# Last quarter of the modulation loaded before the second weight halves, in the opening of a two-layer hybrid encoder kernel

## What was changed

The last quarter of the modulation is loaded ahead of the second weight halves. Three small tables move to ScalarE's queue, and their products on TensorE to its wait for the first h; they go to another bank, from which ScalarE, not VectorE, copies them. GpSimd splits the fourth and fifth tile's first halves later, and starts the second halves only when six blocks of h are done. ScalarE scales the last quarter's rows ahead of blocks 4 and 5 and rounds the second weight halves after them. VectorE takes one row block of the next quarter before it reads the sums of quarters 1 and 2.

```diff
@@ -213,7 +213,7 @@
         s_ident = sem("ident_done")
         s_c0, s_const = sem("consts_filled"), sem("consts_done")
         s_crow, s_cT = sem("c_loaded"), sem("c_transposed")
-        s_rows, s_small = sem("rows_loaded"), sem("small_loaded")
+        s_rows, s_small, s_tab = sem("rows_loaded"), sem("small_loaded"), sem("tables_loaded")
         s_xrow = [sem(f"x_loaded{t}") for t in range(PAIRS)]
         s_xsq = sem("x_squared")
         s_rT, s_cols, s_cact = sem("rows_transposed"), sem("cols_done"), sem("silu_c_done")
@@ -225,7 +225,7 @@
         s_adam, s_mod = sem("ada_summed"), sem("mod_done")
         s_gsl, s_gsu, s_gsm = sem2("gate_slab_loaded"), sem2("gate_slab_used"), sem("gate_summed")
         s_bndc, s_bndw = sem("band_copied"), sem("band_written")
-        s_ds, s_ea0 = sem("dskip_spread"), sem("exp_a_log")
+        s_ds, s_dsc, s_ea0 = sem("dskip_spread"), sem("dskip_copied"), sem("exp_a_log")
         s_sq, s_sum, s_stat = sem("square_done"), sem("squares_added"), sem("stat_product")
 
         s_glog, s_gseed, s_gread = sem("group_log"), sem("group_seed"), sem("group_mean_read")
@@ -343,7 +343,7 @@
 
         gate_slab = [xbc[:, 2 * i:2 * i + 2, :].rearrange("p a b -> p (a b)") for i in range(2)]
         gate_acc = xbc[:, 4:6, :].rearrange("p a b -> p (a b)")
-        N_ROWS, N_SMALL = 6 + 1, 3 + 1 + 2 + 1
+        N_ROWS, N_SMALL, N_TAB = 6 + 1, 2 + 1 + 1, 1 + 2
 
 
         @block.sync
@@ -396,15 +396,13 @@
             wide(0)
             quarter(1)
             quarter(2)
+            quarter(3)
             wide(1)
-            quarter(3)
-            with nc.allow_non_contiguous_dma("three tables of 32 values"):
-                for i, src in enumerate((dt_bias, a_log, d_skip)):
+            with nc.allow_non_contiguous_dma("two tables of 32 values"):
+                for i, src in enumerate((dt_bias, a_log)):
                     sp.dma_start(hpar[:, i, :], src.rearrange("l h -> h l")).then_inc(s_small, 16)
             sp.dma_start(sm[:, 0:DEPTH, :], attn_sinks.unsqueeze(0).broadcast_to([P, DEPTH, HEADS])
                          ).then_inc(s_small, 16)
-            sp.dma_start(stage_rel, rel_bias).then_inc(s_small, 16)
-            sp.dma_start(stage_hot, onehot).then_inc(s_small, 16)
             sp.dma_start(icnt[:, :, :], inv_count.unsqueeze(0).broadcast_to([P, BT_, 16])).then_inc(s_small, 16)
             def section(l, first, n, w, col, after_two=None):
                 for j in range(0, n // 2):
@@ -582,10 +580,14 @@
 
             for l in range(DEPTH):
                 if l == 0:
-                    for u, b in WIDE:
+                    for u, b in WIDE[:3]:
                         split_half(l, u, b, 0)
+                    pool.wait_ge(s_h, 2)
+                    split_half(l, *WIDE[3], 0)
                     add_products(1)
+                    split_half(l, *WIDE[4], 0)
                     add_products(2)
+                    pool.wait_ge(s_h, 6)
                     for u, b in WIDE:
                         split_half(l, u, b, 1)
                     add_products(3)
@@ -749,11 +751,11 @@
                 mm(psB[:, half * SEQ:half * SEQ + FOLD], sel[:, :], folded[:, half, :]).then_inc(s_adam, 1)
 
             def small_tables():
-                pe.wait_ge(s_small, 16 * N_SMALL)
-                mm(psC1[0:HEADS, 0:BANDW], stage_rel, stage_hot)
+                pe.wait_ge(s_tab, 16 * N_TAB)
+                mm(psA_halves[1][0:HEADS, 0:BANDW], stage_rel, stage_hot)
                 for i in range(KT):
                     for e in range(2):
-                        last = mm(psC1[e * 64:(e + 1) * 64, 256 + 2 * i:258 + 2 * i],
+                        last = mm(psA_halves[1][e * 64:(e + 1) * 64, 256 + 2 * i:258 + 2 * i],
                                   ident[0:SH, 2 * i + e:2 * i + e + 1].broadcast_to([SH, 64]), hpar[:, 2, :])
                 last.then_inc(s_ds, 1)
 
@@ -784,13 +786,15 @@
             pe.wait_ge(s_cols, 2)
             pe.wait_ge(s_xc, 2)
             pe.wait_ge(s_xca, 2)
+            small_tables()
             for q in range(QUARTERS):
                 for i in range(5):
                     if q < QUARTERS - 1 and i == 3:
                         quarter_sums(q + 1)
+                    if (q, i) == (0, 3):
+                        pe.wait_ge(s_bndc, 1)
+                        pe.wait_ge(s_dsc, 1)
                     wide_part(i, 2 * q, 2 * q + 2)
-                if q == 2:
-                    small_tables()
 
             def scores(l, p):
                 pe.wait_ge(s_nm, l * PAIRS + p)
@@ -1091,6 +1095,10 @@
             f(sm[:, 4, 4:5], eps[:, 0:1], ACT.Sqrt)
             for t in range(PAIRS):
                 x_square(t)
+            with nc.allow_non_contiguous_dma("a table of 32 values"):
+                act.dma_start(hpar[:, 2, :], d_skip.rearrange("l h -> h l")).then_inc(s_tab, 16)
+            act.dma_start(stage_rel, rel_bias).then_inc(s_tab, 16)
+            act.dma_start(stage_hot, onehot).then_inc(s_tab, 16)
             seed(rms, 1)
 
             def x_out():
@@ -1126,14 +1134,18 @@
             h_high(0, 1)
             w_hi_half(0, 2, 0, 0)
             products(1)
+            act.wait_ge(s_ds, 1)
+            f(stage_band, psA_halves[1][0:HEADS, 0:BANDW], ACT.Copy).then_inc(s_bndc, 1)
+            f(dskip[:, :, :], psA_halves[1][:, 256:256 + 2 * KT].rearrange("p (i l) -> p l i", l=DEPTH), ACT.Copy
+              ).then_inc(s_dsc, 1)
             products(2)
             h_high(0, 2)
             h_high(0, 3)
+            products(3)
+            h_high(0, 4)
+            h_high(0, 5)
             for u, b in WIDE:
                 w_hi_half(0, u, b, 1)
-            h_high(0, 4)
-            h_high(0, 5)
-            products(3)
             w_hi_part(0, 2, 1)
             h_high(0, 6)
             h_high(0, 7)
@@ -1439,9 +1451,14 @@
             mean_square(rms, s_xsq, PAIRS, sm[:, 4])
             root_of(rms, 1)
             use_rows(0, ((2, 4), (3, 5), (4, 6), (5, 7)))
+            def rows_of(q):
+                return tuple((k - OWN[q], k) for k in range(OWN[q], KT))
+
             for q in range(QUARTERS):
                 if q == 0:
                     dve.wait_ge(s_cols, 2)
+                elif q < QUARTERS - 1:
+                    use_rows(q + 1, rows_of(q + 1)[:1])
                 quarter_mod(q)
                 if q == 0:
                     dve.wait_ge(rms[3], 1)
@@ -1452,10 +1469,9 @@
                 h_low(0, 2 * q)
                 h_low(0, 2 * q + 1)
                 if q < QUARTERS - 1:
-                    use_rows(q + 1, tuple((k - OWN[q + 1], k) for k in range(OWN[q + 1], KT)))
-            dve.wait_ge(s_ds, 1)
-            nc.vector.tensor_copy(stage_band, psC1[0:HEADS, 0:BANDW]).then_inc(s_bndc, 1)
-            nc.vector.tensor_copy(dskip[:, :, :], psC1[:, 256:256 + 2 * KT].rearrange("p (i l) -> p l i", l=DEPTH))
+                    use_rows(q + 1, rows_of(q + 1)[min(q, 1):])
+            dve.wait_ge(s_small, 16 * N_SMALL)
+            dve.wait_ge(s_dsc, 1)
             for l in range(DEPTH):
                 nc.vector.tensor_copy(sink[:, l, :].rearrange("p (e i) -> p e i", e=2),
                                       sm[:, l, :].rearrange("p (i e) -> p e i", e=2))
```

## What the kernel has to compute

```python
def _layer(x, mod, ...):
    shift, scale, gate = jnp.split(mod, 3, axis=-1)
    h = _rmsnorm(x, norm_w) * (1.0 + scale[:, None]) + shift[:, None]
    proj = h @ w_in
    ...   # attention with banded bias, pooling, SSD with d_skip; merged by gates
    return x + gate[:, None] * (merged @ w_out)

c_act = jax.nn.silu(c)
for l in range(DEPTH):
    mod = c_act @ w_ada[l] + b_ada[l]
    x = _layer(x, mod, ...)
return _rmsnorm(x, final_norm_w)
```

## The kernel as it stood

| | |
|---|---|
| median of 3 runs | 1149.72 us (1149.33 to 1151.75) |
| the profiled execution | 1150.65 us, span 1148.9 us |
| TensorE busy | 1127.0 us (98%) |
| VectorE, ScalarE, GpSimd busy | 57%, 46%, 48% |
| TensorE busy and granted clock, 45 to 50 us | 3.95 of 5 us, 1.00 |
| TensorE busy and granted clock, 50 to 60 us | 10.00 of 10 us, 0.83 |
| DMA share, 12 to 40 us | 1.10 (all engines busy throughout) |
| DMA share, 45 to 50 us | 0.49 |

### Its profile

How to read it: one execution, slowest core, us unless ns; L and a number is a source line. 1 busy time by engine, 2 the same in 40 slices (tenths; PEclk the granted TensorE clock), 3 DMA queues, 4 the chain that set the end, 5 groups by cost and what they waited for, 6 DMA issues and landing times.

```text
span 1148.9 us, 15398 instructions
## 1 busy us (share of the span) xinstructions
PE 1127.0 (98%) x5930; PEld 929.1 (81%) x5930; DVE 653.6 (57%) x804; ACT 525.2 (46%) x908; POOL 557.1 (48%) x404
## 2 busy tenths in 40 slices
PE   6999999999999999999999999999999999999997
PEld 5678888888888887888898788888788888788886
DVE  5707456569887555537460635665988854132275
ACT  5445266655445523223542535666545553232333
POOL 5534544445445455545813363444445544455541
PEclk7999999999999999999999999999999999999999
DMA  9655423335443455744313463224443523333332
GB/s 322 200 114 182 149 71 92 89 106 134 109 114 89 137 156 161 224 147 120 85 37 99 143 200 93 74 75 125 117 122 77 137 64 105 97 110 93 92 100 84
DMA packets 217226, 139.23 MB, mean 121 GB/s; under 512 B 11929, under 2 KB 207553, under 8 KB 217153
## 3 DMA queue, kind: packets, MB, share of 16 engines
q1 hardware_dynamic: 216504, 137.59, 41.5%
q10 hardware_dynamic: 648, 0.66, 0.2%
HBM read 135.08 MB, written 2.62 MB: 120 GB/s over the span
## 4 chain that ended last, share of the span: by engine, by line
PE 92%; POOL 3%; DVE 2%; ACT 1%; DMA 1%; issue 0%; SPq 0%; DVEq 0%; ACTq 0%
PE main L628 79%; PE psC L628 4%; PE psA L628 4%; PE psB L628 3%; POOL w_lo L554 3%; DVE psC L1380 1%; DMA zs<-in_w_ada 1%; PE psB L834 1%; PE psB L814 1%; DVE h_lo L1426 0%; ACT w_hi L1023 0%; PE psC L843 0%; ACT h_hi L1023 0%; SPq L369 0%; DVE tmp L1380 0%
## 5 line engine op out<-in xcount | busy, mean ns | idle before, releaser
L554 POOL TENSOR_TENSOR w_lo<-raw,w_hi 128x512 fp32r<-128x512 f32 x344 | 507.6, 1497 | 545.5 <-ACT w_hi L1023 545.3
L628 PE MATMUL main<-h_hi,w_hi 128*128 128x512 f32 (+1 forms) x1104 | 438.3, 397 | 6.5 <-DVE h_lo L1426 5.5
L628 PE MATMUL main<-h_hi,w_lo 128*128 128x512 f32 (+1 forms) x1104 | 427.7, 387 | 0.0
L628 PE MATMUL main<-h_lo,w_hi 128*128 128x512 f32 (+1 forms) x1104 | 427.4, 387 | 0.0
L1023 ACT ACTIVATE w_hi<-raw 128x512 fp32r<-128x512 f32 x344 | 199.5, 623 | 299.5 <-PE main L628 213.4
L628 PEld LDWEIGHTS main<-h_hi,w_hi 128*128 128x128 f32 x1104 | 207.7, 188 | 60.5 <-issue 15.7
L628 PEld LDWEIGHTS main<-h_hi,w_lo 128*128 128x128 f32 x1104 | 207.7, 188 | 43.2
L628 PEld LDWEIGHTS main<-h_lo,w_hi 128*128 128x128 f32 x1104 | 208.0, 188 | 41.4 <-issue 1.9
L1700 DVE TENSOR_TENSOR tmp<-main,misc 128x512 f32<-128x512 f32 x32 | 22.1, 690 | 169.3 <-PE main L628 169.3
L1546 DVE SCALAR_TENSOR_TENSOR misc<-main,cols,misc 128x511 f32<-128x511 f32 (+2 forms) x96 | 71.9, 749 | 61.1 <-ACT misc L1023 58.5
L628 PE MATMUL main<-y_hi,w_hi 128*128 128x512 f32 x256 | 100.5, 393 | 0.0
(11 more groups left out here) (258 smaller groups left out, 1256.2 us busy)
## 6 DMA issues: line engine op xcount, KB each, us to landing
raw<-in_w_in SPq DMA_DIRECT2D x124, 512.0 KB, 3.8
xbc<-in_w_ada SPq DMA_DIRECT2D x16, 512.0 KB, 4.9
zs<-in_w_ada SPq DMA_DIRECT2D x16, 512.0 KB, 4.6
raw<-in_w_pc SPq DMA_DIRECT2D x16, 512.0 KB, 3.8
raw<-in_w_out SPq DMA_DIRECT2D x16, 512.0 KB, 3.7
zs<-in_w_ada SPq DMA_DIRECT2D x16, 256.0 KB, 7.4
xbc<-in_w_in SPq DMA_DIRECT2D x8, 512.0 KB, 7.3
big<-in_w_ada SPq DMA_DIRECT2D x16, 256.0 KB, 7.2
```

What stands on the lines that cost most here:

```text
L554: nc.gpsimd.tensor_tensor(lo_b[:, cut, :], raw_b[:, cut, :], hi_b[:, cut, :].bitcast(F32), ALU.subtract).then_inc(s_split[b], 2 * BT_ // kt)
L628: return nc.tensor.matmul(o, a, b_, start=start, stop=stop)
```

## A guess before measuring

TensorE was taken to bound the kernel (98% busy). Last sums +4.8 us, without table products, start the last quarter +1.9 us at full clock; with about 2 us half-clock loss up to +3.8, likeliest +2.9: 1152.6 us, range 1149.4 to 1155.0.

## Timing with the edit

Slower: a run takes 0.56% more time than it did.

The changed kernel takes 1156.43 us (median of 7, 1155.38 to 1159.04), the kernel before, run in turn with it, 1151.12 us (median of 7). The ratio is 1.0056, 95% interval 1.0045 to 1.0067: slower by 5.2 to 7.7 us; the medians alone are 5.3 us apart. The profiled execution took 1156.43 us, span 1154.7 us, 5.8 us over the span of before.

A forecast was written before the change was run, and what follows sets the result against it.

The forecast's parts named there:

- The main cause: GpSimd: last quarter's two additions, behind five subtractions, end at about 52.5, not 47.5; last sums at 54.0, +4.8 us.
- The start of the subtractions: GpSimd: second weight halves' subtractions start no earlier than the end of h_lo of blocks 4 and 5; expected 43.5 us.
- the price of the clock: TensorE behind its long wait for the last sums: probably a half-clock stretch, about 2 us lost again.
- its two terms, 1.05 and 2.7: TensorE after the wait, before the last quarter: last column sums 1.05 us, then two parts 2.7 us.
- The way to 1148.5 us: Opening: early tables raise the clock, h of blocks 4, 5 done by 42, no half-clock stretch; chance of faster 0.10.
- The small tables: TensorE's tail before the last quarter: their products (54.43 to 56.00) leave it, about -1.6 us.

## Review

### Why the direction was right and the size was not

**The main cause, found as forecast.** The prediction said that the last column sums would be late because GpSimd's program holds the two additions of the last quarter's products behind five subtractions, which now wait for six blocks of h. So it was. The subtractions began at 44.32 instead of 35.71 us, the additions at 50.54 instead of 44.78, VectorE stood 6.67 us for them, and TensorE's last column sums began at 54.83 instead of 49.18. With the additions alone moved ahead of that wait the changed kernel took 1149.05 us, a ratio to the kernel before of 0.9993, where the changed kernel has 1.0056; with that wait alone put into the kernel before it took 1157.79 us, ratio 1.0064. Moving the additions takes the whole loss away, and the wait alone makes it. In the changed kernel the wait is not the only thing that makes the subtractions late: ScalarE now rounds the weights that they need behind blocks 4 and 5 of h, the first at 43.36 to about 43.9. So with the wait taken out alone they could have begun some 0.4 us earlier at most; that was not run.

```profile
43.36 1.13 ACT L1027 ACTIVATE w_hi<-raw 128x512 fp32r<-128x512 f32 x2
```

**Not the order of loads.** With the second weight halves loaded ahead of the last quarter again, and nothing else undone, the kernel took 1157.38 us (ratio 1.0059): GpSimd stood 11.36 us for h_lo, not for data.

**The start of the subtractions, 0.8 us off.** The prediction placed them at 43.5 us, after the sixth block of h. This was finished at 44.25, much as before (44.27). The row block that VectorE takes in the wait for the second quarter's sums was not free: its data landed at 31.84, VectorE stood 2.13 us for it with the sums already there, and h of the third block went to TensorE at 35.52 instead of 34.04. VectorE was still done with its rows of the third quarter 0.4 us earlier (39.18 for 39.58), but TensorE, whose parts had begun late, came to their sums at 39.71, no earlier than before (39.63). The last sums were thus put at 54.0 and came at 54.83.

```profile
31.84 0.75 DVE L1390 TENSOR_SCALAR psC<-zs,fcol 128x512 f32<-128x512 f32 x1 [2.13 <-DMA zs<-in_w_ada]
```

**A wait that was not named.** TensorE stood 2.16 us, until 45.65, for the second weight halves; before it was 0.20 us in that place. It cost nothing here, since TensorE had to stand for the last sums anyway, until 54.83. It is why TensorE came to them at about 49.9 and not at 48.7, as predicted. With the additions ahead of the subtractions this wait stays.

**The step that failed: the price of the clock.** From the start of the last sums to the last quarter the prediction counted 3.9 us at full clock (its two terms, 1.05 and 2.7, make 3.75), which with the later start was +1.9 us over before. For the half clock behind the long wait it named "about 2 us" as probable, but its likeliest time took only 1.0 of them, the middle of +1.9 and +3.8. Measured was 6.71 us: the sums 1.87 instead of 1.05 us, the two parts 4.98 (56.56 to 61.54) instead of 2.7. The terms as measured are 1.9, 0.8 for the later start and 2.8 for the clock, together the 5.5 us by which the last quarter moved. Against the kernel before, which had a half-clock stretch of its own, the sum is: sums 5.65 us later, sums and parts together 1.46 us longer (6.71 for 5.25), 1.57 us of table products gone, 5.54 in all. With useless matmuls in the wait the same stretch took 4.12 us (0.23 of them a wait for h_lo, as at full clock TensorE reaches the last quarter ahead of VectorE), so 2.6 of the 2.8 follow from TensorE's idle 4.77 us in these profiles. The times bear this out less sharply: that kernel took 1155.31 us (ratio 1.0041), about 1.7 us less than the changed one by the ratios, and the intervals overlap. A consequence that one calls probable belongs in the likeliest time whole. The predicted 1152.6 us also stood on a median of before of 1149.72; beside the changed kernel it was 1151.12. Of the 3.8 us between the predicted and the measured time 1.4 are this base; the range ended 5.3 us above its base, and 5.3 us is what the two medians are apart.

A wait is paid once as idle time, and again in the work behind it; here the second payment, 2.6 us, was over half of the first, 4.77. The Trainium skill, "TensorE: Matmul & The Clock Gate", Part 1, says that the throttled state is the default and "activity releases the throttle". The trace agrees: half clock behind the idle wait, full clock where useless matmuls filled it.

**The way to 1148.5 us, not worked out.** The prediction named a case in which the subtractions start at 42 and no half-clock stretch follows. The additions would still stand behind them: by its own terms the last sums would come at 52.5, 3.3 us later than before, against 1.6 us for the tables and, from the kernel before (4.34 us for two parts of 2.7), 1.6 us for the old half-clock stretch. That is about the time of before, not 1.2 us less. The subtractions took 6.3 us in either kernel.

**The small tables, right.** Their 1.57 us (54.43 to 56.00) left the tail, and at 19.57 to 22.17, at half clock, they did not hold the first tile up: it started at 22.77 instead of 23.27. The kernel with the late subtractions alone, where the tables stay in the tail, started its last quarter 2.1 us after the changed one.

### What to carry to other kernels

An engine's program is a queue: before a wait is put in front of a block of work, look at what stands behind that block and who waits for it. Work on the longest chain (here two additions of 2.7 us in all) goes ahead of work that only has to be in time. And price a new wait of TensorE of several us with the half-clock stretch behind it, read from a stretch of the same kernel.

### What the runs showed of the hardware

- The first two h_lo of VectorE, in the kernel before and in the changed one:

```profile
21.36 3.46 DVE L1426 SCALAR_TENSOR_TENSOR h_lo<-tmp,mod,h_hi 128x512 fp32r<-128x512 f32 x2
```

```profile
21.87 1.41 DVE L1438 SCALAR_TENSOR_TENSOR h_lo<-tmp,mod,h_hi 128x512 fp32r<-128x512 f32 x2
```

  They took 3.46 us together in the kernel before, while GpSimd ran three subtractions in 4.19 us, and 1.41 us in the changed kernel, where GpSimd was held back until they were done. The Trainium skill, "SBUF — State Buffer", section "Who interferes with whom", says that a VectorE instruction with two SBUF inputs contends with a GpSimd instruction that reads SBUF; h_lo has two such inputs, and the trace agrees. The operation that has one of its inputs in PSUM (h before rounding) took 1.40 us for two in the kernel before, next to the same subtractions.
- Where a half-clock stretch falls differs between executions. The changed kernel's profile has 1.00 from 36 to 40 us, while two kernels with the same TensorE work up to there have 0.57, after the same idle 1.8 to 1.9 us (the one with the old order of loads and the one with useless matmuls later on). With the additions first, a 2.16 us wait was followed by 0.63 us matmuls; the same wait of the changed kernel by 0.40 us ones. What decides this was not tried; differences of 1 to 2 us between two kernels with such waits need several runs.
